# Putting the even butterflies and the first three forward products of a Hyena convolution ahead of the last feature's short convolution and token transposes

## Chip, core and metric

The kernel runs on one core of one Trainium2 chip. The metric is the device time of one execution in microseconds (us). TensorE (PE) does matrix products and transposes into PSUM, VectorE (DVE) does elementwise work, ScalarE (ACT) copies and activates, GpSimd (POOL) and the queue of SyncE (SP) issue transfers. Each engine runs its own list of instructions in order; between engines there are only semaphores, which one engine raises and another waits for.

## What is computed

One layer of a hybrid trunk over 1024 latent and 128 context tokens: adaLN modulation, one input projection, attention beside a Hyena long convolution, an output projection with layer norm, and a mixture of experts. The change lies where the Hyena part begins:

```python
up = jnp.pad(u, ((0, 0), (1, 1), (0, 0)))
uc = up[:, :-2] * short_w[0] + up[:, 1:-1] * short_w[1] + up[:, 2:] * short_w[2] + short_b
parts = jnp.split(uc.astype(jnp.float32), HY_ORDER + 1, axis=-1)
spec = hyena_filters(L, w1, b1, w2, b2, w3, freq, decay)
z = parts[0]
for o in range(HY_ORDER):
    zc = jnp.fft.irfft(jnp.fft.rfft(z, n=2 * L, axis=1) * spec[None, :, o], n=2 * L, axis=1)[:, :L]
    z = parts[o + 1] * (zc + z * skip[o].astype(jnp.float32))
```

`u` has 3 x 512 channels. The first 512 are the signal z, the others are the two gates; the last 128 channels (feature 11) belong to the second gate alone.

## The kernel before

**Feature stage.** The 1536 Hyena channels are handled as 12 features f of 128 channels. For each, TensorE projects 1152 tokens into three PSUM banks (banks 0 to 2 for even f, 3 to 5 for odd f), VectorE runs the width-3 convolution from PSUM into `uc` (six instructions: L1915, L1916 by the helper at L1591, L1917, for latent and for context tokens), TensorE turns the nine 128x128 tiles of `uc` into bank 6 (`to_tokens`, in three groups of 4, 4 and 1), and ScalarE copies each group out (`copy_tokens`, L944) into `U[f // 4]`. Bank 6 holds one group, so each group waits until the last one has been copied (`tokens_copied`). The transposes of feature f - 1 stand between the projections of feature f. Those of the last feature, f = 11, stand alone behind everything (L1282).

**Hyena stage.** The convolution is a Fourier transform split into butterflies over eight token tiles (VectorE) and 128x128 products by class (TensorE). There are four phases s (two orders by two halves of 256 channels) with 11 classes each, 44 in all, numbered q. A phase starts with `hy_even`, `hy_odd` and `hy_odd_tiles` on VectorE, which read `U[0]` and write `AF_h`; `z_transformed` tells TensorE how far they are: after the eighth instruction of `hy_even` the classes 0, 8 and 4, which come first in CLS_ORDER, may go. For each q TensorE does `forward(q)` (2 or 4 products), VectorE weighs the result with the stored filter spectrum (`weigh_class(q)`, four instructions, two for the phases 1 and 2), and TensorE does `inverse(q)`, for which it waits on `w_ready`. Three forwards run ahead of the first inverse. Phase 0 reads channels 0 to 255 of `U[0]`, the features 0 and 1.

**Order around the change.** It is written out by hand. VectorE: convolution of feature 11, wait for `tokens_copied` 36 (all 12 x 3 groups), `hy_even`, `hy_odd`, `hy_odd_tiles`, then `weigh_class(0)`. TensorE: the three groups of feature 11, a wait for the last late modulation rows and for the inverse matrices (`mats_loaded` 48), a wait for `tokens_copied` 36, the forwards 0 to 2, then forward(3), inverse(0), forward(4), inverse(1) and so on. SyncE's queue loads the spectra of a class (`gbuf`, 256 KB, L543) in a ring of three. The ring lies over `uc`, so the first three loads wait for `tokens_product` 36, that is for the last transpose (L537). `AF_h` and its work tiles lie over the projection's weights and inputs, so `hy_even` needs the last projection to be done.

Of the kernel before, what the change touches and what calls it, by code (L numbers as in the profile page):

```python
# [47 lines left out]
FEATS = 3 * HW // P  # L48
# [108 lines left out]
def build(nc, I, O):  # L157
    ctx = ExitStack()
    with ctx:
# [16 lines left out]
        def sem(name):  # L176
            if name not in sems:
                sems[name] = ctx.enter_context(nc.semaphore(name))
            return sems[name]
# [911 lines left out]
        def _(pe):  # L1091
# [166 lines left out]
            def to_tokens(f, i):  # L1258
                pe.wait_ge(sem("conv_ready"), f + 1)
                g = 3 * f + i  # L1260
                if g:
                    pe.wait_ge(sem("tokens_copied"), g)
                for a, t in enumerate((range(0, 4), range(4, 8), range(8, 9))[i]):
                    last = turn(bank(6, P, at=P * a), uc[:, f % 2, P * t:P * (t + 1)])
                last.then_inc(sem("tokens_product"), 1)

            for f in range(FEATS):
# [5 lines left out]
                for part, (t0, t1) in enumerate(((0, 512), (512, 1024), (1024, T))):  # L1273
# [5 lines left out]
                    if f:  # L1279
                        to_tokens(f - 1, part)  # L1280
                    modulation_late(3 * f + part)
            for i in range(3):  # L1282
                to_tokens(FEATS - 1, i)
            pe.wait_ge(sem("mod_copied"), MOD_CHUNKS - COND_CHUNKS)
            pe.wait_ge(sem("mats_loaded"), 48)

# [1 line left out]
            def forward(q):  # L1288
                s, idx = divmod(q, HY_CLS)
                k, c = CLS_ORDER[idx], HY_PHASES[s][1]  # L1290
                pe.wait_ge(sem("z_transformed"), 3 * s + (PART_OF.get(k, 3) if k < NCLS else 1))
                if q >= 4:
                    pe.wait_ge(sem("w_ready"), q - 3)
                re, im = (spectrum_bank(q)[:, i, :] for i in range(2))
                if k in (0, 8) or k >= NCLS:
                    z = AF_h[:, k, c] if k < NCLS else U[0][:, NLAT, c]
                    mm(re, mat(k, 0), z)
                    last = mm(im, mat(k, 2), z)
                else:
                    mm(re, mat(k, 0), AF_h[:, k, c], True, False)  # L1300
                    mm(re, mat(k, 1), AF_h[:, 8 + k, c], False, True)
                    mm(im, mat(k, 2), AF_h[:, k, c], True, False)
                    last = mm(im, mat(k, 0), AF_h[:, 8 + k, c], False, True)
                last.then_inc(sem("z_product"), 1)

            def inverse(q):
                s, idx = divmod(q, HY_CLS)
                k = CLS_ORDER[idx]
                w = [wbuf[:, q % HY_RING, i, :] for i in range(4)]
                pe.wait_ge(sem("w_ready"), q + 1)  # L1310
                if k < NCLS:
                    n = NCLS * s + idx
                    if n >= 3:
                        pe.wait_ge(sem("inverse_copied"), n - 2)
                    re, im = (inverse_bank(n)[:, i, :] for i in range(2))
                    first, final = True, True
                else:
                    re = bank(7, HALF)
                    first, final = k == NCLS, k == NCLS + 1
                mm(re, mat(k, 3), w[0], first, False)  # L1320
                if sums_on_pe(s, idx):
                    mm(re, minus_cos[:, k, :], w[1], False, False)
                    mm(re, mat(k, 5), w[3], False, False)
                last = mm(re, mat(k, 5), w[2], False, final)
                if k < NCLS and k not in (0, 8):
                    mm(im, mat(k, 4), w[0], True, False)
                    if sums_on_pe(s, idx):
                        mm(im, mat(k, 5), w[1], False, False)
                        mm(im, mat(k, 3), w[3], False, False)
                    last = mm(im, mat(k, 3), w[2], False, True)  # L1330
                last.then_inc(sem("inverse_product"), 1)

            pe.wait_ge(sem("tokens_copied"), 3 * FEATS)
            for q in range(3):
                forward(q)
            for q in range(4 * HY_CLS):
                if q + 3 < 4 * HY_CLS:
                    forward(q + 3)
                inverse(q)


# [218 lines left out]
        def _(dve):  # L1560
# [149 lines left out]
            def hy_odd_tiles(c):  # L1710

                x, a, w = U[0][:, 0:NLAT, c], AF_h[:, :, c], TT_h
                axpy1(w[:, 8, :], w[:, 3, :], C2, x[:, 4, :])
                axpy1(pair(a, 1, 3), w[:, 5:7, :], C1, w[:, 0:2, :])
                axpy1(w[:, 9, :], w[:, 3, :], C2, x[:, 4, :], ALU.subtract)
                axpy1(a[:, 15, :], w[:, 2, :], C3 / C1, w[:, 4, :])
                axpy1(a[:, 13, :], w[:, 4, :], -C3 / C1, w[:, 2, :])
                axpy1(pair(a, 7, 5), w[:, 5:7, :], -C1, w[:, 0:2, :])
                axpy1(pair(a, 9, 11), pair(a, 15, 13), -C1, w[:, 8:10, :], ALU.subtract)
                own(dve.scalar_tensor_tensor(pair(a, 15, 13), pair(a, 15, 13), -C1, w[:, 8:10, :], ALU.mult, ALU.add))  # L1720
                dve.sem_inc(sem("z_transformed"), 1)
# [185 lines left out]
            for f in range(FEATS):  # L1907
                ps0 = 1536 * (f % 2)
                dve.wait_ge(sem("feature_product"), f + 1)
                if f >= 2:  # L1910
                    dve.wait_ge(sem("tokens_product"), 3 * (f - 1))
                out = uc[:, f % 2, :]
                for lc, (t0, t1) in enumerate(((0, LAT), (LAT, T))):
                    w = [tap_s[:, f, lc, i:i + 1] for i in range(4)]
                    own(dve.tensor_scalar(out[:, t0:t1], PS[:, ps0 + t0:ps0 + t1], w[1], w[3], ALU.mult, ALU.add))  # L1915
                    axpy(out[:, t0 + 1:t1], PS[:, ps0 + t0:ps0 + t1 - 1], w[0], out[:, t0 + 1:t1])  # L1916
                    ins = dve.scalar_tensor_tensor(out[:, t0:t1 - 1], PS[:, ps0 + t0 + 1:ps0 + t1], w[2], out[:, t0:t1 - 1],  # L1917
                                                   ALU.mult, ALU.add)
                    own(ins) if lc == 0 else give(ins, "conv_ready")
                if f < NTILE:  # L1920
                    norm_and_rotate(f)


            dve.wait_ge(sem("tokens_copied"), 3 * FEATS)
            halves = [c for o, c in HY_PHASES]

            hy_even(halves[0])
            hy_odd(halves[0])
            hy_odd_tiles(halves[0])
            for idx in range(HY_CLS):  # L1930
                weigh_class(idx)
                if idx == 1:
                    hy_even(halves[1])
                if idx == 3:
                    hy_odd(halves[1])
                if idx == 5:
                    hy_odd_tiles(halves[1])
# [346 lines left out]
```

## Time and profile before

| | us |
|---|---|
| median of 3 runs | 1671.89 (1671.75 to 1672.05) |
| profiled execution, whole time | 1672.83 |
| its span, first to last instruction | 1671.0 |
| TensorE busy in the span | 1498.2 (90%) |
| VectorE busy | 944.3 (57%) |
| ScalarE busy | 370.2 (22%) |
| mean granted TensorE clock | 0.941 of full speed |

The feature stage ends at 525.9 us of the span, the Hyena stage runs from there to 731.4 us, the attention and the experts follow. Times below are in us from the start of the span. "Idle before" is how long the engine stood before the row's first instruction, and the arrow names what released it. A projection or class product in fp32 leaves two records in the trace for each matmul.

### The profile page before, as it was taken

What the parts mean: (1) busy time and instruction counts of PE and PEld (TensorE: products, weight loads), DVE (VectorE), ACT (ScalarE), POOL (GpSimd) and SP (SyncE); (2) the same over time, 40 slices, a digit from 0 to 9 for tenths busy, and PEclk for the clock granted to TensorE, in tenths of its full rate; (3) what the DMA queues carried; (4) which work ended last, traced back from release to release, by engine and by line L of the source; (5) the groups of instructions that cost most, each with busy time, mean ns of one, the idle gap of its engine ahead of it and who ended that gap; (6) DMA issues with size and microseconds to landing.
All of it is one profiled execution on the core that took longest, in us unless ns stands there. A gap on an engine that the chain in (4) does not pass through costs nothing. (4 is left out here: it accounts for less than half of the span.)

```text
span 1671.0 us, 22627 instructions
## 1 busy us (share of the span) xinstructions
PE 1498.2 (90%) x8510; PEld 1082.8 (65%) x8510; DVE 944.3 (57%) x1557; ACT 370.2 (22%) x710; POOL 368.1 (22%) x623
## 2 busy tenths in 40 slices
PE   6689988999997899948999997999469999999985
PEld 2457766444444788737888874555458888888852
DVE  3768876366644999985656653443723333333316
ACT  2453342111110111125665551010000000000004
POOL 0330330011110000000231317746122222122114
PEclk9699999999998899969999997999579999999998
DMA  9412123233322212230000004111278998998845
GB/s 294 165 66 89 42 76 117 67 115 126 113 82 79 69 59 64 69 111 1 2 1 1 2 1 163 64 64 53 86 275 320 330 334 326 330 333 328 306 172 216
DMA packets 102965, 230.28 MB, mean 138 GB/s; under 512 B 12807, under 2 KB 70727, under 8 KB 94120
## 3 DMA queue, kind: packets, MB, share of 16 engines
q1 hardware_dynamic: 78968, 195.86, 32.8%
q0 software_dynamic: 10960, 20.80, 3.5%
q10 hardware_dynamic: 12960, 12.59, 2.2%
q8 instruction: 49, 0.80, 0.2%
q14 instruction: 28, 0.23, 0.0%
HBM read 204.66 MB, written 40.01 MB: 146 GB/s over the span
## 5 line engine op out<-in xcount | busy, mean ns | idle before, releaser
L1093 PE MATMUL PS<-buffer 128*128 128x128 f32 (+7 forms) x5638 | 1256.4, 380 | 90.3 <-DVE buffer L1578 26.5
L1093 PEld LDWEIGHTS PS<-buffer 128*128 128x128 f32 (+2 forms) x5638 | 870.6, 195 | 446.9 <-issue 310.9
L1578 DVE TENSOR_TENSOR buffer<-buffer 128x256 f32<-128x256 f32 (+15 forms) x452 | 260.8, 601 | 18.3 <-ACT buffer L944 4.6
L1096 PE MATMUL PS<-buffer 128*128 128x128 f32 x1176 | 166.4, 284 | 47.2 <-DVE buffer L1578 24.2
L1096 PEld LDWEIGHTS PS<-buffer 128*128 128x128 f32 x1176 | 137.6, 155 | 76.7 <-issue 48.9
L1578 DVE TENSOR_TENSOR buffer<-PS,buffer 128x512 f32<-128x512 f32 (+3 forms) x143 | 94.4, 689 | 134.3 <-PE PS L1093 119.0
L1578 DVE TENSOR_TENSOR buffer<-buffer,PS 128x256 f32<-128x256 f32 (+3 forms) x55 | 27.6, 502 | 205.8 <-PE PS L1093 195.2
L1998 DVE TENSOR_SCALAR_CACHE_REDUCE buffer<-PS 128x1152 f32<-128x1152 f32 (+1 forms) x72 | 89.2, 1239 | 40.1 <-PE PS L1093 39.4
L986 ACT ACTIVATE buffer<-buffer 128x1152 f32<-128x1152 f32 (+1 forms) x72 | 83.7, 1163 | 102.5 <-DVE buffer L1998 102.5
L1067 ACT ACTIVATE buffer<-PS 128x256 f32<-128x256 f32 x33 | 12.6, 383 | 372.7 <-PE PS L1093 317.1
L2014 DVE COPY buffer<-PS 128x640 f32<-128x640 f32 x64 | 52.8, 825 | 60.4 <-PE PS L1096 60.3
L1395 PE MATMUL PS<-buffer 128*64 128x128 f32 x1168 | 79.3, 279 | 4.3 <-ACT buffer L1019 0.9
L1915 DVE TENSOR_SCALAR buffer<-PS,buffer 128x1024 f32<-128x1024 f32 (+1 forms) x24 | 21.0, 877 | 105.1 <-PE PS L1093 104.7
L662 POOL TENSOR_TENSOR buffer<-buffer 128x256 f32<-128x256 f32 (+4 forms) x45 | 17.9, 397 | 273.6 <-ACT buffer L992 270.2
L1395 PEld LDWEIGHTS PS<-buffer 128*64 128x64 f32 x1168 | 62.6, 137 | 19.1 <-ACT buffer L1019 13.1
L2190 DVE SCALAR_TENSOR_TENSOR buffer<-PS,buffer 128x1024 f32<-128x1024 f32 x33 | 42.4, 1284 | 40.6 <-PE PS L1093 40.6
L646 POOL TENSOR_TENSOR buffer<-buffer 2x256 f32<-2x256 f32 x16 | 11.9, 746 | 235.3 <-ACT buffer L821 235.3
L1591 DVE SCALAR_TENSOR_TENSOR buffer<-buffer 128x512 f32<-128x512 f32 (+6 forms) x69 | 56.6, 820 | 2.4
L753 POOL COPY buffer<-buffer 128x1 int32 x32 | 5.8, 183 | 234.1 <-DVE buffer L2190 234.1
L2174 DVE COPY buffer<-PS 128x1024 f32<-128x1024 f32 x33 | 40.4, 1224 | 24.0 <-PE PS L1096 24.0
L744 POOL DMA_INDIRECT expert_outputs<-buffer x36 | 36.4, 1011 | 47.7 <-POOL buffer L753 25.5
L632 POOL TENSOR_TENSOR buffer<-buffer 128x256 f32<-128x256 f32 x8 | 8.7, 1085 | 168.4 <-ACT buffer L843 168.4
(165 smaller groups left out, 937.7 us busy)
## 6 DMA issues: line engine op xcount, KB each, us to landing
buffer<-in_exp_w_gate SPq DMA_DIRECT2D x33, 1024.0 KB
buffer<-in_exp_w_up SPq DMA_DIRECT2D x33, 1024.0 KB
buffer<-in_exp_w_down SPq DMA_DIRECT2D x33, 1024.0 KB
buffer<-in_w_mod SPq DMA_DIRECT2D x24, 1024.0 KB, 5.9
filter_spectra<-buffer ACTq DMA_DIRECT2D x88, 128.0 KB, 1.7
buffer<-filter_spectra SPq DMA_DIRECT2D x44, 256.0 KB, 2.6
buffer<-in_w_in SPq DMA_DIRECT2D x9, 1024.0 KB, 5.2
buffer<-expert_outputs SPq DMA_DIRECT2D x4, 1536.0 KB, 17.9
```

What stands on the lines that cost most here:

```text
L744: pool.indirect_dma_start(out=y_d[:, :], out_offset=bass.IndirectOffsetOnAxis(ap=rows, axis=0), in_=ybuf[:, s, :], in_offset=None, bounds_ ...
L986: act.activation(probs[:, i % 2, 0:n], probs[:, i % 2, 0:n], ACT.Exp, bias=nmax[:, i:i + 1], scale=-1.0, accum_out=psums[:, i:i + 1]).then ...
L1093: return nc.tensor.matmul(out, lhsT, rhs, start=start, stop=stop)
L1096: return nc.tensor.transpose(out, in_, ident)
L1395: last = nc.tensor.matmul(PS[HD * u:HD * (u + 1), at:at + P], vals, probsT[:, (first + u) % 4, a, :], start=a == 0, stop=a == len(tiles) - ...
L1578: return dve.tensor_tensor(out, a, b, op)
L1591: own(dve.scalar_tensor_tensor(out, a, s, b, ALU.mult, op))
L1915: own(dve.tensor_scalar(out[:, t0:t1], PS[:, ps0 + t0:ps0 + t1], w[1], w[3], ALU.mult, ALU.add))
L1998: dve.tensor_scalar(probs[:, i % 2, 0:n], PS[:, 0:n], -1.0, None, ALU.mult, ALU.min, accum_out=nmax[:, i:i + 1]).then_inc(sem("max_ready"), 1)
L2014: dve.tensor_copy(probsT[:, i % 4, 4:9, :], PS[:, 2048:2688].rearrange("p (t n) -> p t n", t=5)).then_inc(sem("probsT_d"), 1)
L2174: dve.tensor_copy(xgT[:, s, :, :], PS[:, 0:1024].rearrange("p (k n) -> p k n", k=KT)).then_inc(sem("xT_ready"), 1)
L2190: dve.scalar_tensor_tensor(ybuf[:, s, :], PS[:, 2048:3072], row_scale[:, s, 0:1], row_gain, ALU.mult, ALU.mult).then_inc(sem("y_ready_to_s ...
```

## The change

On VectorE, in the loop over features, the last feature (f = 11) first waits for `tokens_copied` 33 (all groups of the features 0 to 10) and does `hy_even` of phase 0, and only then its own convolution. The wait for `tokens_copied` 36 goes from before the butterflies to before `weigh_class(0)`. On TensorE the waits for the late modulation rows and the matrices and the forwards 0, 1 and 2 go ahead of the three transpose groups of feature 11, and the wait for `tokens_copied` 36 goes between forward(5) and inverse(2). No instruction is added or left out, and the wait for 33 is the only new one.

```diff
@@ TensorE
                     if f:
                         to_tokens(f - 1, part)
                     modulation_late(3 * f + part)
-            for i in range(3):
-                to_tokens(FEATS - 1, i)
             pe.wait_ge(sem("mod_copied"), MOD_CHUNKS - COND_CHUNKS)
             pe.wait_ge(sem("mats_loaded"), 48)
...
-            pe.wait_ge(sem("tokens_copied"), 3 * FEATS)
             for q in range(3):
                 forward(q)
+            for i in range(3):
+                to_tokens(FEATS - 1, i)
             for q in range(4 * HY_CLS):
                 if q + 3 < 4 * HY_CLS:
                     forward(q + 3)
+                if q == 2:
+                    pe.wait_ge(sem("tokens_copied"), 3 * FEATS)
                 inverse(q)
@@ VectorE
                 dve.wait_ge(sem("feature_product"), f + 1)
                 if f >= 2:
                     dve.wait_ge(sem("tokens_product"), 3 * (f - 1))
+                if f + 1 == FEATS:
+                    dve.wait_ge(sem("tokens_copied"), 3 * f)
+                    hy_even(HY_PHASES[0][1])
                 out = uc[:, f % 2, :]
...
-            dve.wait_ge(sem("tokens_copied"), 3 * FEATS)
             halves = [c for o, c in HY_PHASES]
 
-            hy_even(halves[0])
             hy_odd(halves[0])
             hy_odd_tiles(halves[0])
+            dve.wait_ge(sem("tokens_copied"), 3 * FEATS)
             for idx in range(HY_CLS):
                 weigh_class(idx)
```

In the lists of instructions below the line numbers of the changed kernel are one to four higher than those of the kernel before on VectorE (L1915 is L1919, L1578 is L1579, L1591 is L1592, L1680 is L1681); the brackets name the semaphores that a row waits for.

VectorE at the end of the feature stage, before. The L1915, L1591 and L1917 rows are the last four of the six of the convolution of feature 11, the rows behind them from 128x1024 on are `hy_even`, and the 128x768 rows the start of `hy_odd`.

```order
L1917 SCALAR_TENSOR_TENSOR buffer<-PS,buffer 128x1023 [waits dve_step]
L1915 TENSOR_SCALAR buffer<-PS,buffer 128x128 [waits dve_step]
L1591 SCALAR_TENSOR_TENSOR buffer<-PS,buffer 128x127 [waits dve_step]
L1917 SCALAR_TENSOR_TENSOR buffer<-PS,buffer 128x127 [waits dve_step]
L1578 TENSOR_TENSOR buffer<-buffer 128x1024 [waits tokens_copied,conv_ready]
L1578 TENSOR_TENSOR buffer<-buffer 128x1024 [waits dve_step]
L1578 TENSOR_TENSOR buffer<-buffer 128x512 [waits dve_step]
L1578 TENSOR_TENSOR buffer<-buffer 128x256 [waits dve_step] x6
L1680 SCALAR_TENSOR_TENSOR buffer<-buffer 128x256 [waits dve_step] x2
L1680 SCALAR_TENSOR_TENSOR buffer<-buffer 128x2x256 [waits dve_step]
L1578 TENSOR_TENSOR buffer<-buffer 128x768 [waits dve_step] x2
```

The same place in the changed kernel.

```order
L1579 TENSOR_TENSOR buffer<-buffer 128x1024 [waits tokens_product,tokens_copied,feature_product,conv_ready]
L1579 TENSOR_TENSOR buffer<-buffer 128x1024 [waits dve_step]
L1579 TENSOR_TENSOR buffer<-buffer 128x512 [waits dve_step]
L1579 TENSOR_TENSOR buffer<-buffer 128x256 [waits dve_step] x6
L1681 SCALAR_TENSOR_TENSOR buffer<-buffer 128x256 [waits dve_step] x2
L1681 SCALAR_TENSOR_TENSOR buffer<-buffer 128x2x256 [waits dve_step]
L1919 TENSOR_SCALAR buffer<-PS,buffer 128x1024 [waits dve_step]
L1592 SCALAR_TENSOR_TENSOR buffer<-PS,buffer 128x1023 [waits dve_step]
L1921 SCALAR_TENSOR_TENSOR buffer<-PS,buffer 128x1023 [waits dve_step]
L1919 TENSOR_SCALAR buffer<-PS,buffer 128x128 [waits dve_step]
L1592 SCALAR_TENSOR_TENSOR buffer<-PS,buffer 128x127 [waits dve_step]
L1921 SCALAR_TENSOR_TENSOR buffer<-PS,buffer 128x127 [waits dve_step]
```

After these come `hy_odd` and `hy_odd_tiles`; their last rows and the first of `weigh_class(0)`, changed kernel:

```order
L1681 SCALAR_TENSOR_TENSOR buffer<-buffer 128x2x256 [waits dve_step]
L1681 SCALAR_TENSOR_TENSOR buffer<-buffer 128x256 [waits dve_step] x3
L1681 SCALAR_TENSOR_TENSOR buffer<-buffer 128x2x256 [waits dve_step] x2
L1721 SCALAR_TENSOR_TENSOR buffer<-buffer 128x2x256 [waits dve_step]
L1579 TENSOR_TENSOR buffer<-PS,buffer 128x512 [waits dve_step,g_loaded0,z_product,tokens_copied]
```

`hy_even` now stands ahead of the convolution, and the wait for the copied tokens has moved from its first instruction to `weigh_class(0)`.

TensorE at the same place, before: the L1096 rows are the transposes of feature 11, the 128x256 rows the forwards 0, 1, 2 and 3.

```order
L1096 MATMUL PS<-buffer 128x128 [waits tokens_copied,conv_ready]
L1093 MATMUL PS<-buffer 128x256 [waits tokens_copied,z_transformed,mats_loaded,mod_copied]
L1093 MATMUL PS<-buffer 128x256
L1093 MATMUL PS<-buffer 128x256 [waits z_transformed]
L1093 MATMUL PS<-buffer 128x256
L1093 MATMUL PS<-buffer 128x256 [waits z_transformed]
L1093 MATMUL PS<-buffer 128x256 x3
L1093 MATMUL PS<-buffer 128x256 [waits z_transformed]
```

And in the changed kernel.

```order
L1093 MATMUL PS<-buffer 128x256 [waits z_transformed,mats_loaded,mod_copied]
L1093 MATMUL PS<-buffer 128x256
L1093 MATMUL PS<-buffer 128x256 [waits z_transformed]
L1093 MATMUL PS<-buffer 128x256
L1093 MATMUL PS<-buffer 128x256 [waits z_transformed]
L1093 MATMUL PS<-buffer 128x256 x3
L1096 MATMUL PS<-buffer 128x128 [waits tokens_copied,conv_ready]
L1096 MATMUL PS<-buffer 128x128 x3
L1096 MATMUL PS<-buffer 128x128 [waits tokens_copied,conv_ready]
L1096 MATMUL PS<-buffer 128x128 x3
L1096 MATMUL PS<-buffer 128x128 [waits tokens_copied,conv_ready]
L1093 MATMUL PS<-buffer 128x256 [waits z_transformed]
```

The eight matmuls of the forwards 0 to 2 have moved ahead of the nine transposes, forward(3) has stayed behind them.

## Rows read from the trace of the kernel before

**Rows 1.** Page, busy us, share of the span and count by engine

```profile
PE 1498.2 (90%) x8510; PEld 1082.8 (65%) x8510; DVE 944.3 (57%) x1557; ACT 370.2 (22%) x710; POOL 368.1 (22%) x623
```

**Rows 2.** Timeline of DVE, 525 to 552: start, length, operation, count, idle before

```profile
525.89 1.34 DVE L1915 TENSOR_SCALAR buffer<-PS,buffer 128x1024 f32<-128x1024 f32 x1 [11.31 <-PE PS L1093]
...
530.73 0.35 DVE L1917 SCALAR_TENSOR_TENSOR buffer<-PS,buffer 128x127 f32<-128x127 f32 x1
535.72 4.97 DVE L1578 TENSOR_TENSOR buffer<-buffer 128x1024 f32<-128x1024 f32 x9 [4.64 <-ACT buffer L944]
...
541.88 1.82 DVE L1578 TENSOR_TENSOR buffer<-buffer 128x768 f32<-128x768 f32 x2
...
549.03 1.29 DVE L1578 TENSOR_TENSOR buffer<-PS,buffer 128x512 f32<-128x512 f32 x2 [0.23 <-DVE buffer L1720]
```

**Rows 3.** Timeline of PE, 505 to 705: start, length, operation, count, idle before

```profile
506.18 0.60 PE L1096 MATMUL PS<-buffer 128*128 128x128 f32 x4
...
531.14 1.11 PE L1096 MATMUL PS<-buffer 128*128 128x128 f32 x4 [5.24 <-DVE buffer L1917]
...
534.87 0.45 PE L1096 MATMUL PS<-buffer 128*128 128x128 f32 x1 [0.77 <-ACT buffer L944]
540.23 7.89 PE L1093 MATMUL PS<-buffer 128*128 128x256 f32 x24 [4.91 <-DVEq L1693]
551.04 7.13 PE L1093 MATMUL PS<-buffer 128*128 128x256 f32 x24 [2.92 <-DVE buffer L1578]
560.93 143.54 PE L1093 MATMUL PS<-buffer 128*128 128x256 f32 x656 [2.76 <-DVE buffer L1578]
```

**Rows 4.** Waits, 530 to 732: who waited for whom, total us, times, longest

```profile
PE PS L1093 <- DVE buffer L1578: 11.4, 5, 2.9
...
DVE buffer L1578 <- ACT buffer L944: 4.6, 1, 4.6
DVE buffer L1578 <- PE PS L1093: 3.1, 4, 1.3
```

**Rows 5.** Timeline of DVE, 555 to 745

```profile
676.98 1.29 DVE L1578 TENSOR_TENSOR buffer<-PS,buffer 128x512 f32<-128x512 f32 x2 [0.63 <-PE PS L1093]
...
729.07 2.37 DVE L1578 TENSOR_TENSOR buffer<-buffer 128x1024 f32<-128x1024 f32 x2
733.84 0.43 DVE L1985 CAST buffer<-buffer 128x512 fp32r<-128x512 f32 x1 [2.39 <-DMA buffer<-in_cache_v]
```

**Rows 6.** Timeline of ACT, 505 to 560, the copies of single transposed tiles

```profile
525.93 0.27 ACT L944 COPY buffer<-PS 128x128 f32<-128x128 f32 x1 [1.31 <-PE PS L1096]
...
535.35 0.27 ACT L944 COPY buffer<-PS 128x128 f32<-128x128 f32 x1 [0.63 <-PE PS L1096]
```

**Rows 7.** Timeline of SP from 528: the loads of filter spectra begin

```profile
535.41 17.82 SPq L465 DMA_DIRECT2D buffer<-filter_spectra  x5
```

**Rows 8.** Issue to landing: first spectra load, then all 44

```profile
DMA to landing us min/median/max: 2.6/2.6/2.6
```

```profile
DMA to landing us min/median/max: 2.5/2.6/4.3
```

**Rows 9.** Timeline of SP, issue of the last matrices, and their median us to landing

```profile
499.79 0.43 SPq L465 DMA_DIRECT2D buffer<-in_mats_neg  x1
```

```profile
buffer<-in_mats_neg SPq DMA_DIRECT2D x1, 704.0 KB, 9.7
```

**Rows 10.** Windows: stretch, length, busy PE, PEld, DVE, ACT, POOL, granted clock, DMA share, GB/s

```profile
528.00:529.00 1.00, 0.00 (x0) 0.00 (x0) 0.96 (x2) 0.00 (x0) 0.00 (x0) 0.58 0.00 0
...
545.00:546.00 1.00, 1.00 (x5) 0.85 (x4) 1.00 (x4) 0.00 (x0) 0.00 (x0) 0.88 0.00 0
...
555.00:556.00 1.00, 1.00 (x5) 0.86 (x4) 1.00 (x4) 0.00 (x0) 0.00 (x0) 0.76 0.01 3
...
562.00:566.00 4.00, 4.00 (x13) 3.21 (x12) 4.00 (x10) 0.58 (x1) 0.00 (x0) 0.57 0.41 133
...
566.00:704.00 138.00, 138.00 (x641) 121.42 (x640) 134.12 (x249) 16.88 (x31) 0.00 (x0) 1.00 0.22 71
```

## The prediction

> **What bounds the kernel now.** I read the busy shares first: TensorE is at 90% of the span and no other engine above 57% [rows 1]. That is an average over stages, so I went to the stretch that the change touches. There the timelines of VectorE and TensorE tell who paces. From the end of the last projection to the first weighing the pace is VectorE's: it convolves feature 11 from 525.89 to 531.08 (the last row starts at 530.73 and takes 0.35), stands for 4.64 us until ScalarE has copied the last transposed tile, and then runs butterflies from 535.72 to 548.80, with `weigh_class(0)` at 549.03 [rows 2]. TensorE stands four times in this stretch, each time for VectorE: 5.24 us before the transposes, 4.91 us before the forwards, 2.92 and 2.76 us before the first inverses [rows 3]. So up to 560.93 VectorE's list alone sets the time. From 560.93 to 704.5 TensorE runs 656 records without a gap [rows 3], while VectorE waits for it four times, 3.1 us in all [rows 4], the last time at 676.98 [rows 5]; behind that VectorE has no idle row up to the end of the stage, 729.07 + 2.37 = 731.4 [rows 5]. The path is therefore VectorE to 560.93, TensorE to 676.98, VectorE to 731.4.
>
> The 4.64 us are what the change is about. They are a round of three engines: transposes and copies in turn through one PSUM bank, from 531.14 to the copy that starts at 535.35 and takes 0.27 [rows 3, 6]. `hy_even` of phase 0 reads features 0 and 1 alone, copied long before, so the wait is for data that it does not use.
>
> **VectorE, step by step.** Lengths are from start to start, since neighbouring instructions overlap a little [rows 2].
> - `hy_even`: 535.72 to 541.88, 6.16 us.
> - `hy_odd` and `hy_odd_tiles`: 541.88 to 549.03, 7.15 us, with the 0.23 us before the weighing.
> - Convolution: 525.89 to 531.08, 5.19 us, and 0.03 us for the handover to the next instruction: 5.22.
>
> Before: 5.19 + 4.64 + 6.16 + 7.15 = 23.14 us from 525.89 to 549.03. Afterwards the first instruction is not the convolution but `hy_even`, and it has a wait of its own: `tokens_copied` 33, the single tile of feature 10, whose transpose stands behind the last projection. ScalarE copies it from 525.93 to 526.20 [rows 6]. VectorE started 0.10 us after the like copy before (535.62 to 535.72) [rows 2, 6], so it starts at 526.30, 0.41 us later than before. Behind that wait everything of VectorE is queued, the convolution too. Then 526.30 + 6.16 + 5.22 + 7.15 = 544.83 for `weigh_class(0)`: **4.20 us earlier** (4.64 gained, 0.41 and 0.03 given back). The length of `hy_even` and of the convolution beside other TensorE work is not shown; both were alone with idle or busy neighbours in these rows, and I take them as they stand.
>
> **TensorE and what hangs on it.** The forwards 0 to 2 need the eighth instruction of `hy_even`. Before, TensorE started 4.51 us after `hy_even` did (540.23 against 535.72) [rows 2, 3]; now at 530.81. They are 8 matmuls, 16 records. A record costs 143.54 / 656 = 0.219 us in the dense stretch at full clock [rows 3, 10], so 0.438 us at half of it. The granted clock fell to half at about 528.2, some 2.3 us after the last projection (0.58 over 528 to 529), and came back at about 545.2 (0.88 over 545 to 546), 5.0 us into the burst of 540.23 [rows 3, 10]. If it comes back 5.0 us into the new burst, 11.4 records take 5.0 us and 4.6 take 1.0: done at 536.8. If it stays at half throughout: 16 x 0.438 = 7.0, done at 537.8. The convolution now ends at 526.30 + 6.16 + 5.19 = 537.65. So the forwards hide between `hy_even` and the end of the convolution, with 0.8 us to spare or 0.15 us over. I take the first, from the nearer row, and keep the second.
>
> The price of the reordering: the transposes of feature 11 begin 6.6 us later, and the spectra loads with them. Before, the queue issued the first at 535.41, 4.27 us after the first transpose [rows 3, 7]. Those transposes ran at half clock: four took 1.11 us, against 0.60 us between projections at full clock (506.18) [rows 3]. Now the first issue is at 537.8 + 4.27 = 542.1 at half clock, and about 1.2 us less (0.5, 0.5 and 0.2 for the groups of 4, 4 and 1), 540.8, at full. It took 2.6 us to land [rows 8]: 543.4 to 544.7. VectorE wants it at 544.83. It is in time in both cases, by 1.4 us or by 0.1; only the longest landing of the 44, 4.3 us [rows 8], would be late: 545.1 to 546.4, that is 0.3 to 1.6 us. The new wait for `tokens_copied` 36 ends with ScalarE's last copy, 4.54 us after the convolution (535.62 against 531.08), at 542.2, and holds nothing. forward(3) follows the transposes, 8 records, at most 3.5 us: done by 545.6, while its weighing is the fourth. inverse(0) starts 2.01 us after `weigh_class(0)` as before (551.04 against 549.03), at 546.84. TensorE's wait for `tokens_copied` 36 before inverse(2) is over long before 556.7 and costs nothing. The wait for the inverse matrices now stands ahead of the transposes: the later of the two loads was issued at 499.79 and took 9.7 us [rows 9], landed at 509.5, 21.3 us before TensorE comes to it.
>
> A rule speaks against such a split. The Trainium skill (TensorE: Matmul & The Clock Gate, Part 1, HAM oscillation) says that matmul bursts divided by waits fall back to half clock again and again, and the same page (Part 4: PE-mode transpose) says that transposes don't count as busy for the clock in the same way. By the second rule the transposes would run at half clock, and the 0.1 us of margin would be the one that counts; by the first, the half-clock rivals below get their chance.
>
> **What becomes of the 4.20 us.** 560.93 becomes 556.73. The two short bursts before it have 2.92 and 2.76 us of room behind them [rows 3], so a slower start of either is hidden. In the dense stretch both engines start 4.20 us earlier in the same relation, and 676.98, 731.4 and the attention behind move with them; the first thing there is a load that waits for the end of the stage, and VectorE waits 2.39 us for it before and after [rows 5]. Sum: span 1671.0 - 4.2 = 1666.8, the profiled execution 1672.83 - 4.2 = 1668.6, and from the median, which is 0.94 us under that execution, 1671.89 - 4.20 = **1667.7 us**.
>
> **Rivals.**
> 1. *The spectra are late.* The first load lands after 544.83. For: the margin is 0.1 us when the transposes run at half clock. Against: 2.6 us is the time of the first load itself. Price up to 1.6 us: 1667.9 to 1669.3, say 1669.0.
> 2. *The clock in the dense stretch moves.* Before, it fell to half at 562.35 and came back by 565.8 (0.57 over 562 to 566) [rows 10], which cost TensorE about 1.7 us; VectorE waits 3.1 us for TensorE in the stretch, so what TensorE wins or loses there reaches the end. Without the dip 1666.0, with a second one 1669.4. For: the bursts ahead are spaced otherwise. Against: the last gap before the dense stretch is set by VectorE and stays near 2.8 us; three runs lie within 0.3 us.
> 3. *Slower: TensorE enters the dense stretch at half clock and stays there.* Place: from 556.7. Before, the clock stayed at half from 528.2 to 545.2, 17.0 us, under thin work, and now the work of these microseconds is cut into smaller pieces. Price: half of each microsecond. At 17.0 us it is 8.5, less the 1.7 already paid, 6.8: 1667.7 + 6.8 = 1674.5. It decides against the change from 11.8 us of half clock on ((4.2 + 1.7) x 2), and beyond 0.2% from 18.5. Against: after each of the three starts of 540.23, 551.04 and 560.93 the clock was full again within 5.0 us, at 545.2, about 555.5 and by 566 [rows 3, 10].
> 4. *It doesn't do what it says:* something other than VectorE sets 549.03, and it moves only the idle time. Then 1671.9. For: spectra loads, copies and matmuls all come later against VectorE. Against: each has been placed above at or before 544.83, the matrices 21 us before.
>
> **How the numbers follow.** About 0.2% of the time, 3.3 us, is what a measurement of this kernel tells from no change, so faster means under 1668.55. Chances: forecast 0.66 (own range 1667.0 to 1668.4); late spectra 0.11; clock better 0.06, clock worse 0.07; no effect 0.06; slower 0.04. Faster by over 0.2% holds the forecast, the better clock and a small part of the late spectra: 0.74. Slower by over 0.2% is the tail of rival 3: 0.03. Within 0.2% the rest: 0.23. The range goes from the better clock, 1665.9, to the far end of late spectra and worse clock with a little for both together, 1669.9; it leaves out no effect, slower, and 0.05 on the low side and in between.
>
> **What would show it.** `hy_even` starts near 526.3, the convolution near 532.5, `hy_odd` follows it without idle time, and `weigh_class(0)` starts near 544.8 with no idle but 0.23 us. TensorE's first forward is at 530.8, the first transpose at 537.7, the first spectra issue between 540.8 and 542.1. The dense stretch begins near 556.7 and lasts 143.5 us, the stage ends near 731.4 - 4.2 = 727.2. Idle time of VectorE before `weigh_class(0)`, released by a transfer, is rival 1; a dense stretch of another length is rival 2 or 3. The forecast is wrong if VectorE's instructions in the new order take longer, or if a stage behind 727 does not move with it.

## The result and the profile after

| | before | after |
|---|---|---|
| median | 1674.89 us (12 runs, 1671.75 to 1675.64) | 1670.48 us (12 runs, 1665.27 to 1674.48) |
| ratio | | 0.9976, 95% interval 0.9965 to 0.9987 |
| span of the profiled execution | 1671.0 | 1672.7 |

The ratio is a gain of 0.24%, 4.0 us of 1674.9, with an interval from 2.2 to 5.9 us. (The two medians differ by 4.4 us, inside the same interval.) The absolute median lies above the forecast's range all the same, since the kernel before also came out 3.0 us higher over these 12 runs than in the first three of them, 1671.89, on which the forecast stood. And the one profiled execution of the changed kernel has a longer span than that of before, though the kernel is faster: two single executions must not be subtracted as wholes here. What can be compared is a distance inside the trace. I measure from one instruction that the change doesn't touch, the transpose of the single tile of feature 10 behind the last projection (T): 525.63 in the trace of before, 528.75 in the trace of after.

Timeline of VectorE in the changed kernel (start, length, operation, count, idle before), the rows that answer to [rows 2]:

```profile
529.45 4.97 DVE L1579 TENSOR_TENSOR buffer<-buffer 128x1024 f32<-128x1024 f32 x9 [11.76 <-ACT buffer L944]
...
535.62 1.33 DVE L1919 TENSOR_SCALAR buffer<-PS,buffer 128x1024 f32<-128x1024 f32 x1
...
540.84 1.83 DVE L1579 TENSOR_TENSOR buffer<-buffer 128x768 f32<-128x768 f32 x2
...
548.01 1.29 DVE L1579 TENSOR_TENSOR buffer<-PS,buffer 128x512 f32<-128x512 f32 x2 [0.26 <-DVE buffer L1721]
```

`hy_even` runs first (6.17 us), the convolution behind it (5.22), the odd butterflies behind that (7.17), and nothing stands between them: the 4.64 us are gone. From T it is 19.26 us to the first weighing, 548.01 - 528.75; before it was 549.03 - 525.63 = 23.40 [rows 2]. That is 4.14 us.

TensorE in the changed kernel, the rows that answer to [rows 3]:

```profile
528.75 0.27 PE L1096 MATMUL PS<-buffer 128*128 128x128 f32 x1
533.96 5.09 PE L1093 MATMUL PS<-buffer 128*128 128x256 f32 x16 [4.94 <-DVEq L1694]
540.86 0.66 PE L1096 MATMUL PS<-buffer 128*128 128x128 f32 x4 [1.81 <-DVE buffer L1921]
...
543.91 3.44 PE L1093 MATMUL PS<-buffer 128*128 128x256 f32 x8
550.02 7.13 PE L1093 MATMUL PS<-buffer 128*128 128x256 f32 x24 [2.66 <-DVE buffer L1579]
...
559.99 143.51 PE L1093 MATMUL PS<-buffer 128*128 128x256 f32 x656 [2.84 <-DVE buffer L1579]
```

The 16 records of the forwards 0 to 2 fill a gap in which TensorE stood before; the transposes follow 1.81 us after them, and the first inverse still waits for VectorE. The timeline of SyncE, against [rows 7], and the landing of the first load, against [rows 8]:

```profile
544.22 16.01 SPq L465 DMA_DIRECT2D buffer<-filter_spectra  x6
```

```profile
DMA to landing us min/median/max: 2.7/2.7/2.7
```

The first spectra land at 546.9, 1.1 us before they are wanted. The first VectorE row of the attention, against [rows 5]:

```profile
733.00 0.43 DVE L1988 CAST buffer<-buffer 128x512 fp32r<-128x512 f32 x1 [2.55 <-DMA buffer<-in_cache_v]
```

T to this row, the length of the stage, is 204.25 us, against 208.21 (733.84 - 525.63): 3.96 us less.

### The profile page after: what moved, and what is told of

Its sections match the earlier page's. It is cut to its first block and busy times, and to the rows that moved or that the text cites. A ratio compares the mean times of both kernels' runs of the same rounds, so it can differ in the third digit from the quotient of the medians.

```text
span 1672.7 us, 22627 instructions
## 1 busy us (share of the span) xinstructions
PE 1501.8 (90%) x8510; PEld 1084.4 (65%) x8510; DVE 943.8 (56%) x1557; ACT 370.5 (22%) x710; POOL 367.9 (22%) x623
## 5 line engine op out<-in xcount | busy, mean ns | idle before, releaser
L1579 DVE TENSOR_TENSOR buffer<-buffer 128x256 f32<-128x256 f32 (+15 forms) x452 | 260.0, 596 | 26.8 <-ACT buffer L944 11.8
L1096 PE MATMUL PS<-buffer 128*128 128x128 f32 x1176 | 165.7, 283 | 45.0 <-DVE buffer L1579 25.0
L1096 PEld LDWEIGHTS PS<-buffer 128*128 128x128 f32 x1176 | 137.0, 155 | 74.0 <-issue 48.9
L1579 DVE TENSOR_TENSOR buffer<-PS,buffer 128x512 f32<-128x512 f32 (+3 forms) x143 | 93.9, 683 | 136.7 <-PE PS L1093 116.1
L1579 DVE TENSOR_TENSOR buffer<-buffer,PS 128x256 f32<-128x256 f32 (+3 forms) x55 | 27.5, 500 | 205.8 <-PE PS L1093 195.2
L1067 ACT ACTIVATE buffer<-PS 128x256 f32<-128x256 f32 x33 | 12.7, 384 | 372.9 <-PE PS L1093 372.9
L1919 DVE TENSOR_SCALAR buffer<-PS,buffer 128x1024 f32<-128x1024 f32 (+1 forms) x24 | 21.0, 876 | 94.7 <-PE PS L1093 94.3
L1592 DVE SCALAR_TENSOR_TENSOR buffer<-buffer 128x512 f32<-128x512 f32 (+6 forms) x69 | 56.6, 820 | 2.4
```

Source lines behind the costliest of these rows:

```text
L1096: return nc.tensor.transpose(out, in_, ident)
L1579: return dve.tensor_tensor(out, a, b, op)
L1592: own(dve.scalar_tensor_tensor(out, a, s, b, ALU.mult, op))
```

## The experiments

The theory (A): in this place VectorE's list sets the time, the gain is its idle time before the butterflies, less what the new first wait costs, and nothing else in the change pays. Against it stand these rivals, by the letters used in the expectations: the stage's own length wanders (B), the forwards put forward are what gains (C), the stage behind is paced by TensorE (D) or by VectorE (F), the spectra loads are not on the path (E).

All distances are from T of the same trace. The third burst is the start of TensorE's long stretch of class products (560.93 before), the stage's end the first VectorE row of the attention. The last column is the ratio to before.

| run | first spectra issued | first weighing | TensorE's third burst | stage's end | ratio (95%) |
|---|---|---|---|---|---|
| before | 9.78 | 23.40 | 35.30 | 208.21 | |
| before again | 9.79 | 23.41 | 35.31 | 209.28 | 0.9998 (0.9987 to 1.001) |
| after | 15.47 | 19.26 | 31.24 | 204.25 | 0.9976 (0.9965 to 0.9987) |
| after again | 15.33 | 19.27 | 31.27 | 204.26 | 0.9974 (0.9961 to 0.9988) |
| VectorE part only | 16.39 | 19.27 | 31.17 | 204.08 | 0.9977 (0.9966 to 0.9988) |
| wait moved only | 9.79 | 18.82 | 30.73 | 203.70 | 0.9971 (0.9959 to 0.9982) |
| wait back | 15.38 | 22.83 | 34.82 | 207.87 | 0.9992 (0.9976 to 1.0008) |
| forwards three times | 21.75 | 24.59 | 36.58 | 210.40 | 1.0014 (1.0001 to 1.0027) |
| forwards first only | 19.34 | 22.16 | 34.15 | 207.85 | 0.9998 (0.9986 to 1.0009) |
| even butterflies later | 9.79 | 18.82 | not alike | 203.57 | 0.9968 (0.9955 to 0.9981) |

### Both kernels again

The kernel before, with no edit:

> The kernel before once more, nothing changed, for a second trace of it. Theory A (the change is worth about 4.1 us inside the Hyena stage, and what set the medians apart from the forecast lies in other stages): the stretch from the last transpose of feature 10 to the first weighing is 23.4 us as in the first trace of before (525.63 to 549.03), to within 0.2 us, and the stage's end comes 208.2 us after that transpose, within 0.5; any difference of the whole time lies before the last projection or behind 740 us. Rival B (the Hyena stage itself takes a different time from execution to execution, for instance by its clock dips): this stretch or the stage's length differs by 1 us or more.

The changed kernel, with no edit:

> The changed kernel once more. Theory A: 19.3 us from the last transpose of feature 10 to the first weighing (528.75 to 548.01 in the first trace of it), stage end 204.3 us after that transpose; whole time 4 us (0.24%) under before on the same chip, the 9 us of spread between its runs coming from the stages ahead and behind. Rival B: the stage's length moves by 1 us or more against the first trace.

The first weighing came within 0.01 us of the first traces in both. The changed kernel's stage end did too (204.26 against 204.25). That of before did not: 209.28 against 208.21. So theory A held for the place of the change, and rival B for 1.07 us behind it. The clock differs there. The first 8 us from about the start of the dense stretch (length, busy PE, PEld, DVE, ACT, POOL, granted clock, DMA share, GB/s), first trace of before:

```profile
560.50:568.50 8.00, 7.57 (x27) 6.39 (x28) 8.00 (x18) 0.98 (x2) 0.00 (x0) 0.79 0.21 69
```

The second trace of before:

```profile
560.50:568.50 8.00, 6.92 (x20) 5.66 (x21) 8.00 (x18) 0.59 (x1) 0.00 (x0) 0.60 0.24 69
```

The second trace of the changed kernel, where the stretch starts at 553.73:

```profile
553.50:561.50 8.00, 7.77 (x36) 6.90 (x37) 8.00 (x18) 1.17 (x2) 0.00 (x0) 1.00 0.23 70
```

A mean of 0.79 is 3.4 us at half clock; 0.60 is 6.4 us, of which 1.1 lie before the work begins at 561.58, so 5.3 us of work at half. The 1.9 more are worth 0.95 us of TensorE's time by this estimate, and its 656 records took 144.48 us there against 143.54 [rows 3], 0.94 more. VectorE was level with the first trace up to the row that starts 47.93 us after T (574.20; 573.55 in the first), and then waited for TensorE once more:

```profile
584.47 1.29 DVE L1578 TENSOR_TENSOR buffer<-PS,buffer 128x512 f32<-128x512 f32 x2 [0.63 <-PE PS L1093]
```

The stage end came 1.07 us later, of which 0.13 is a later landing behind the stage (2.52 us of waiting for `in_cache_v` against 2.39). In the third window there is no half clock at all, and the stage end is not earlier for it: from the first weighing it is 184.99 us there (204.26 - 19.27), 184.81 in the first trace of before (208.21 - 23.40), which had the dip. TensorE at full clock got ahead and then stood for VectorE, until 26.5 us after the first weighing (568.27 - 541.73):

```profile
553.73 13.19 PE L1093 MATMUL PS<-buffer 128*128 128x256 f32 x60 [2.00 <-DVE buffer L1579]
568.27 6.96 PE L1093 MATMUL PS<-buffer 128*128 128x256 f32 x31 [1.35 <-DVE buffer L1579]
```

From there it did the other 596 records in 128.90 us. Without the time that it stood the stretch is 142.09 us (13.19 + 128.90). The dip of 3.4 us made it 143.54, 1.45 more, which is about the room that TensorE has in its first 15 us, so that dip was hidden. The half clock in the second trace of before made it 144.48, 2.39 more, and what went beyond the room cost its full price.

The whole times differ by other stages. T itself is 525.63 and 526.27 in the two traces of before, 528.75 and 522.46 in the two of the changed kernel, while the instructions ahead of T are the same. Much of this is there early: the first instruction of `norm_scales`, some 65 us in, comes at different times (count, lengths, then start of the first and of the last). After:

```profile
L1839 DVE TENSOR_SCALAR buffer<-PS x4: 160/162/164, 67.2 to 248.4; 128x4 f32<-128x4 f32 x4
```

After again:

```profile
L1839 DVE TENSOR_SCALAR buffer<-PS x4: 161/162/164, 63.3 to 244.1; 128x4 f32<-128x4 f32 x4
```

3.9 of the 6.3 us between the two values of T are there before the first filter is normalised. Behind the stage, from the first cast to the end of the span, it is 939.7 us in one (1672.7 - 733.00) and 937.2 in the other (1663.9 - 726.72).

### VectorE's part alone

VectorE stays as in the changed kernel, TensorE goes back to the order of before. From the changed kernel:

```diff
+            for i in range(3):
+                to_tokens(FEATS - 1, i)
             pe.wait_ge(sem("mod_copied"), MOD_CHUNKS - COND_CHUNKS)
...
+            pe.wait_ge(sem("tokens_copied"), 3 * FEATS)
             for q in range(3):
                 forward(q)
-            for i in range(3):
-                to_tokens(FEATS - 1, i)
...
-                if q == 2:
-                    pe.wait_ge(sem("tokens_copied"), 3 * FEATS)
                 inverse(q)
```

> VectorE as in the changed kernel (the even butterflies ahead of the last convolution), TensorE as before (transposes of feature 11 first, then the forwards). Theory A, VectorE's list alone sets the first weighing: it comes 19.3 us after the last transpose of feature 10, as in the changed kernel, since the first forward is done about 0.7 us before it is needed; the second burst of TensorE starts about 6 us later than in the changed kernel and has 2.8 us of room, so the dense stretch and the stage's end may come 0 to 3.5 us later: stage end 204.3 to 207.5 us after that transpose, whole time 1 to 4 us under before. Rival C, the forwards put forward are what gains: first weighing 21 us or more, little or no gain.

The first weighing came at 19.27, the stage end at 204.08, both as in the changed kernel. TensorE in this run:

```profile
540.04 1.12 PE L1096 MATMUL PS<-buffer 128*128 128x128 f32 x4 [11.85 <-DVE buffer L1920]
...
544.78 12.03 PE L1093 MATMUL PS<-buffer 128*128 128x256 f32 x48 [0.56 <-ACT buffer L944]
559.10 6.09 PE L1093 MATMUL PS<-buffer 128*128 128x256 f32 x27 [2.29 <-DVE buffer L1578]
```

TensorE stands 11.85 us, then does both bursts in one and is done 2.29 us before the next is due. It had room for all the forwards where they stood: the TensorE part of the change gains no time, and the stage end came 0.2 us under the expected range, which had allowed for a late second burst. What that part does give is margin: here the first spectra are issued 0.9 us later than in the changed kernel (16.39 against 15.47), after transposes at half clock (0.50 over 540.0 to 544.5), and land 0.3 us before they are wanted (544.32 + 2.6 against 547.20), not 1.1. Rival C fell.

### Only the wait moved

From the kernel before:

```diff
-            dve.wait_ge(sem("tokens_copied"), 3 * FEATS)
+            dve.wait_ge(sem("tokens_copied"), 3 * (FEATS - 1))
             halves = [c for o, c in HY_PHASES]
 
             hy_even(halves[0])
             hy_odd(halves[0])
             hy_odd_tiles(halves[0])
+            dve.wait_ge(sem("tokens_copied"), 3 * FEATS)
             for idx in range(HY_CLS):
```

> The kernel before with one edit: the wait for all copied tokens goes from before the even butterflies to before the first weighing, and nothing is put in another order. Theory A: VectorE runs from the last convolution through the butterflies without idle time, 5.2 + 6.2 + 7.15 us, and as the convolution covers the copy of feature 10's last tile, the 0.41 us that the changed kernel gives back stay: first weighing 18.8 to 18.9 us after the last transpose of feature 10 (23.4 before, 19.3 changed), stage end 203.8, whole time 4.5 us (0.27%) under before. Rival C, the reordering is needed for the gain, because transposes and forwards would wait for one another: first weighing 20 us or later.

18.82 us to the first weighing and 203.70 to the stage end, each as theory A had it: 4.58 and 4.51 us under before, 0.44 and 0.55 under the change. VectorE:

```profile
523.68 1.34 DVE L1915 TENSOR_SCALAR buffer<-PS,buffer 128x1024 f32<-128x1024 f32 x1 [11.31 <-PE PS L1093]
542.24 1.29 DVE L1578 TENSOR_TENSOR buffer<-PS,buffer 128x512 f32<-128x512 f32 x2 [0.26 <-DVE buffer L1720]
```

These two are the only rows there with idle time before them. The convolution starts 0.26 us after T, while `hy_even` in the changed kernel starts 0.70 after it, since it waits for ScalarE's copy of that tile. And the spectra are there early, issued 9.79 us after T. Nothing needed to be reordered, and rival C fell here too. In whole times the two can't be told apart (0.9971 and 0.9976 with overlapping intervals); the 0.4 us are shown in the traces alone.

### The wait put back

From the changed kernel:

```diff
+            dve.wait_ge(sem("tokens_copied"), 3 * FEATS)
             hy_odd(halves[0])
             hy_odd_tiles(halves[0])
-            dve.wait_ge(sem("tokens_copied"), 3 * FEATS)
```

> The changed kernel with the wait for all copied tokens put back between the last convolution and the odd butterflies; all else as changed. Theory A (the gain is the idle time of VectorE that this wait made, and nothing else): VectorE stands again, about 4 us, from the end of the convolution until ScalarE's last copy; first weighing 22.9 to 23.4 us after the last transpose of feature 10 (19.3 in the changed kernel, 23.4 before), whole time within 0.1% of before. Rival C (the forwards ahead of the transposes are what gains): first weighing stays below 21 us.

```profile
541.92 1.83 DVE L1579 TENSOR_TENSOR buffer<-buffer 128x768 f32<-128x768 f32 x2 [3.63 <-ACT buffer L944]
...
549.06 1.29 DVE L1579 TENSOR_TENSOR buffer<-PS,buffer 128x512 f32<-128x512 f32 x2 [0.23 <-DVE buffer L1721]
```

VectorE stands 3.63 us again, and the first weighing falls back to 22.83, 0.07 under the expected range. The ratio is 0.9992, no change within the interval. This idle time is 1.0 us shorter than the 4.64 of before, because the transposes now follow matmuls more closely and the first group takes 0.66 us and not 1.11 (granted clock 0.91 over 538 to 542 here, 0.50 over 531 to 536 before). Less the 0.44 us of the new first wait, that is the 0.57 us by which the weighing stays ahead of before. The wait is what made the gain.

### The forwards three times

From the changed kernel; the two added rounds compute what is computed again:

```diff
-            for q in range(3):
-                forward(q)
+            for counted in (False, False, True):
+                for q in range(3):
+                    forward(q, counted)
```

> The changed kernel with the forwards 0, 1 and 2 done three times over (the same products into the same banks, counted once), so that 32 more matmul records stand ahead of the transposes of feature 11: 7.0 us more of TensorE at full clock. It measures the margin of the spectra. Theory A: the first spectra load is issued 20.6 to 21.3 us after the last transpose of feature 10 (15.3 to 15.5 in the changed kernel), lands 2.7 us later, and VectorE, ready at 19.3, stands for it: first weighing 23.3 to 24.1 us, the whole gain gone; whole time within 0.1% of before. Rival E (VectorE waits for something else there, and the loads are not on the path however late): first weighing stays under 20 us.

```profile
531.48 13.54 PE L1093 MATMUL PS<-buffer 128*128 128x256 f32 x48 [4.94 <-DVEq L1696]
```

```profile
550.86 1.29 DVE L1581 TENSOR_TENSOR buffer<-PS,buffer 128x512 f32<-128x512 f32 x2 [5.58 <-DMA buffer<-filter_spectra]
```

VectorE stands 5.58 us for the first spectra, and the kernel is slower than before by 0.14% (0.01% to 0.27%). Rival E fell: the loads are on the path once the transposes are late. The issue came at 21.75, 0.45 later than my range, and with it the weighing at 24.59: the burst took 13.54 us, not 12.1 to 12.7, so more of it ran at half clock than I had allowed. The whole time, too, missed what was expected, 0.1% around before. Of the 2.19 us by which the stage end lies behind that of before, 1.19 are there at the first weighing; the rest is mainly TensorE's 656 records, which took 144.45 us and not 143.54.

### The forwards first, the convolution first too

TensorE as in the changed kernel, VectorE as in the run with only the wait moved:

```diff
-                if f + 1 == FEATS:
-                    dve.wait_ge(sem("tokens_copied"), 3 * f)
-                    hy_even(HY_PHASES[0][1])
...
+            dve.wait_ge(sem("tokens_copied"), 3 * (FEATS - 1))
             halves = [c for o, c in HY_PHASES]
 
+            hy_even(halves[0])
             hy_odd(halves[0])
```

> TensorE as in the changed kernel (forwards 0 to 2 ahead of the transposes of feature 11), VectorE with the convolution first and the wait moved to the first weighing, as in the run with only the wait moved. The transposes then wait for the forwards, and these for the eighth even butterfly, 4.5 us behind the convolution. Theory A: first spectra load issued 18.5 to 20.8 us after the last transpose of feature 10, landed 2.7 us later, first weighing 21.3 to 23.6 us: 0 to 2 us under before, against 4.6 in the run with only the wait moved. Rival C (forwards first is what gains): first weighing 19.3 us or less.

```profile
545.76 1.29 DVE L1579 TENSOR_TENSOR buffer<-PS,buffer 128x512 f32<-128x512 f32 x2 [3.59 <-DMA buffer<-filter_spectra]
```

The first spectra are issued at 19.34 and the first weighing is at 22.16, both in the expected ranges, and VectorE stands 3.59 us for the spectra: the transposes, ready to go after the convolution, wait for forwards that wait for `hy_even`. The stage end came 0.36 us under before, and the ratio is 0.9998. Late spectra are the trap that the forecast's first rival named. Against the run with only the wait moved (18.82), the forwards put first lose 3.34 us here: TensorE's move does harm unless `hy_even` is moved ahead with it.

### The even butterflies of the second phase later

On top of the run with only the wait moved:

```diff
             for idx in range(HY_CLS):
                 weigh_class(idx)
-                if idx == 1:
+                if idx == 2:
                     hy_even(halves[1])
```

> The run with only the wait moved, and one edit more: the even butterflies of the second phase come behind the third weighing and not behind the second. TensorE then gets the third class 6.2 us sooner. Theory D, as the forecast had it (from its dense stretch on TensorE sets the pace and VectorE's 3.1 us of waits come from TensorE starting that stretch late): the waits shrink to nearly nothing and the stage's end comes up to 3.1 us sooner, 200.6 to 202 us after the last transpose of feature 10 against 203.7. Theory F (VectorE paces the stretch too, and its four waits are fixed by the order of the work at the phases' starts, since they were alike to 0.01 us in traces with different clock dips): stage end 203.2 to 203.7 us, at most one of the four waits gone, whole time within 0.05% of the run with only the wait moved.

TensorE with only the wait moved (T is 523.42):

```profile
568.78 31.57 PE L1093 MATMUL PS<-buffer 128*128 128x256 f32 x145 [1.41 <-DVE buffer L1578]
```

And in this run (T is 526.60):

```profile
559.18 3.72 PE L1093 MATMUL PS<-buffer 128*128 128x256 f32 x16 [1.16 <-DVE buffer L1578]
564.12 6.31 PE L1093 MATMUL PS<-buffer 128*128 128x256 f32 x28 [1.22 <-DVE buffer L1578]
571.94 3.29 PE L1093 MATMUL PS<-buffer 128*128 128x256 f32 x14 [1.50 <-DVE buffer L1578]
```

TensorE got its work sooner, stood for VectorE more often, and came to the same row at the same distance from T: 45.36 us with only the wait moved, 45.34 here. VectorE's four waits stayed what they were, 3.1 us in all [rows 4], and the stage end is 203.57 against 203.70; 0.08 of this is a shorter wait for the landing behind the stage (2.38 against 2.46). The numbers are those that theory F expected. They show that VectorE sets the pace at the start of the stretch as well, up to 26.5 us after the first weighing.

Behind that row this run decides nothing, as its edit changed nothing there: in both runs TensorE does 596 records in 128.9 us without a gap. Other traces decide it, against theory F. When TensorE fell behind by more than its room (before again, forwards three times, forwards first only), VectorE waited for it and the time from the first weighing to the stage end grew by 0.9 to 1.1 us. From there to VectorE's last wait [rows 5] TensorE's list sets the time, as theory D has it. With 0.9968 the run is the fastest by its ratio, but 0.13 us in the traces is all that sets it apart from the run with only the wait moved.

## Why the prediction was right and wrong

- **VectorE's sum** (4.64 gained, 0.41 and 0.03 given back, 4.20): 4.14 measured at the first weighing, 3.96 at the stage's end, where a later landing of the load behind it took 0.16 back (2.55 against 2.39 us of waiting). That `hy_even` and the convolution keep their length in the new order was taken without a row; they took 6.17 and 5.22 us against 6.16 and 5.22. Whole time by the ratio 4.0. The new first wait cost what was forecast: `hy_even` 0.70 us after T and the convolution 0.26 before, 0.44 apart.
- **TensorE's side**: first forward 5.21 us after T (forecast 5.18), first transpose 12.11 (12.05), first spectra 15.47 and 15.33 (15.2 to 16.5), landed in 2.7 (2.6). The burst of the forwards was shorter than the 6.0 us of the estimate, 5.09 and 5.75 in the two traces, so it ended 1.8 and 1.2 us ahead of the transposes, not 0.8. The margin of the spectra was 1.1 us, near its good end; the two late-spectra runs show that the risk was real.
- **The absolute time, the step that failed**: "from the median ... 1671.89 - 4.20". The base was the median of three runs within 0.3 us of each other, and I took this closeness for the level of the kernel; the nine runs behind them all lie above, from 1672.48 to 1675.64. Over 12 runs that median is 1674.89, over 35 later ones 1674.42 with a span from 1668.48 to 1678.03, over 35 more 1673.99. Whether the first three were low by bad luck, and why executions differ so much, stays open. The forecast difference on the measured base would have been 1674.89 - 4.20 = 1670.69, where 1670.48 was measured. The range had terms for every step of the change and none for the base, though its width of 4 us was under what the kernel does by itself.
- **The path, a second wrong step**: "VectorE to 560.93, TensorE to 676.98, VectorE to 731.4". The first hand-over is some 15 us later: up to 26.5 us after the first weighing (575.6 in the trace of before) TensorE has about 1.4 us of room, which the dip hid in that trace. From there to 676.98 TensorE does set the time. It did no harm to the number, as both engines moved together.
- **The clock rival** had 1.7 us either way, because "what TensorE wins or loses there reaches the end". What it wins in its first 15 us does not: the dip took 1.45 us of TensorE's time, and without it nothing was gained (after again). What it loses does: 1.9 us more at half clock cost 0.94 us (before again), half of it, as forecast; a dip as long as a second one did not come. This happened to the kernel before, so it is not a cost of this change. The argument against this rival, "three runs lie within 0.3 us", fell with the base.
- **The clock between the bursts.** Before, the granted clock was 0.50 over 531 to 536. In the changed kernel it was 0.72 over the forwards (533.96 to 539.05) and 0.57 over 544.0 to 547.5; in its second trace 0.64 over 527.7 to 533.5 and then 1.00 over 533 to 538. So it did fall to half between bursts, though not after each; the Trainium skill (TensorE: Matmul & The Clock Gate, Part 1, HAM oscillation) says that bursts divided by waits do this. The transposes ran at a granted clock of 0.94 (540.86 to 544.00) and 1.00, and not at half as the forecast drew from the same page (Part 4: PE-mode transpose); in the run with VectorE's part only, after 11.85 us of standing, it was 0.50 over 540.0 to 544.5. None of this set the time, because VectorE did.
- **Slower and no effect**: neither came, and the mechanism of the slower one, a long half clock at the start of the dense stretch, was at most 6.4 us long in the traces read, where 11.8 were needed.

## What to carry to other kernels

When an engine stands before work that doesn't need the data it waits for, move the wait to the first instruction that does, before reordering anything: here one moved wait gives the whole gain, and 0.4 us more than the reordering. Products put ahead of a step that releases a transfer can cost what they gain, so look up what waits for the step that is passed over. A stretch without a gap on one engine can still have room at its start: look at a trace in which that engine ran faster, and at one in which it ran slower. And take a distance between two fixed instructions of one trace for effects of a few microseconds, and for the base level of a forecast more than three runs of one sitting.

## What was unexpected of the hardware

- The same instructions ahead of the changed place took 522.46 to 528.75 us in ten traces, 6.3 us of spread, and what follows the Hyena stage 935.8 (the wait put back, 1669.9 - 734.10) to 939.7 us. Why was not tried; between the two traces of the changed kernel 3.9 of the 6.3 us lie in the first 65 us.
- The half clock at the start of the dense stretch went with the gap that TensorE stood before it. With gaps of 4.44 to 4.53 us (before again, forwards three times, forwards first only) the first 8 us (from just ahead of the stretch) had a mean clock of 0.60 to 0.65 and the stage took 185.7 to 185.9 us from the first weighing on; with 2.65 to 2.84 us (before, after, wait back) it was 0.79, with 2.00 and 2.29 us (after again, VectorE part only) 1.00, and the stage took 184.8 to 185.0 in either case. The run with only the wait moved had 1.00 behind a gap of 2.76 us, so the gap alone doesn't decide. The longest gaps stood where the burst ahead had run at full clock (5.45 us for 24 records): a faster burst was followed by a slower stretch. What sets the length of the dip stays open.
